# Last norm, residual and output of a hybrid decoder layer, with tokens on the partitions

**Trace summary.** The page is one execution under the profiler, slowest core; times in us unless marked ns, Lnnn a source line. Parts: engine busy times, 40 slices in busy tenths (PEclk is TensorE's granted clock), DMA queues, the critical chain, the costliest instruction groups (busy, mean ns, idle before and its releaser), DMA issues.

```text
span 839.4 us, 11406 instructions; the slowest of 8 cores (833.0 to 839.4 us)
## 1 busy us (share of the span) xinstructions
PE 714.6 (85%) x4472; PEld 434.0 (52%) x4472; DVE 282.6 (34%) x723; ACT 222.5 (27%) x570; POOL 43.6 (5%) x121
## 2 busy tenths in 40 slices
PE   5899999999999999999989899776766666666576
PEld 4697988879797987879354233111211111111123
DVE  6855564746566574645242200000000000000002
ACT  6543444625444452543222110000000000000001
POOL 1120110202010020200100000000000000000000
PEclk9999999999999999999999899999999999999997
DMA  9999966563846656493999999999999999999993
GB/s 279 341 301 346 315 194 224 148 228 117 256 141 175 211 169 206 118 287 121 295 311 334 340 337 331 343 345 344 337 337 344 345 342 330 347 347 343 329 344 137
DMA packets 34522, 231.70 MB, mean 276 GB/s; under 512 B 4653, under 2 KB 5045, under 8 KB 7333
## 3 DMA queue, kind: packets, MB, share of 16 engines
q1 hardware_dynamic: 33013, 227.29, 80.0%
q0 software_dynamic: 1312, 3.65, 3.4%
q10 hardware_dynamic: 144, 0.04, 0.0%
HBM read 228.47 MB, written 2.49 MB: 275 GB/s over the span
## 4 chain that ended last, share of the span: by engine, by line
PE 55%; DMA 38%; ACT 3%; DVE 2%; SPq 1%; issue 1%; ACTq 0%; DVEq 0%
PE psum L842 32%; DMA raw<-in_w_gate_up 24%; DMA raw<-in_w_down 12%; PE psum L846 8%; PE psum L848 7%; PE psum L847 7%; DMA raw<-in_w_in 3%; ACT sg L618 1%; ACT whi L438 1%; SPq L509 1%; SPq L516 0%; PE psum L966 0%; PE psum L1070 0%; PE psum L1058 0%; DVE wlo L444 0%
## 5 line engine op out<-in xcount | busy, mean ns | idle before, releaser
L842 PE MATMUL psum<-raw,u 128*36 128x512 f32 x672 | 158.4, 603 | 64.2 <-DMA raw<-in_w_gate_up 60.9
L846 PE MATMUL psum<-u_hl,whi 128*128 128x276 f32 x512 | 162.5, 317 | 3.0 <-DVE wlo L444 3.0
L848 PE MATMUL psum<-u_hl,wlo 128*128 128x276 f32 x512 | 149.4, 292 | 0.0
L847 PE MATMUL psum<-u_hl,whi 128*128 128x276 f32 x512 | 149.0, 291 | 0.0
L842 PEld LDWEIGHTS psum<-raw,u 128*36 128x36 f32 x672 | 35.8, 113 | 183.6 <-DMA raw<-in_w_gate_up 111.6
L842 PE MATMUL psum<-raw,fh 128*36 128x512 f32 x336 | 80.7, 607 | 29.9 <-DMA raw<-in_w_down 29.9
L846 PEld LDWEIGHTS psum<-u_hl,whi 128*128 128x128 f32 x512 | 98.1, 192 | 12.0 <-issue 6.8
L847 PEld LDWEIGHTS psum<-u_hl,whi 128*128 128x128 f32 x512 | 97.9, 191 | 0.0
L848 PEld LDWEIGHTS psum<-u_hl,wlo 128*128 128x128 f32 x512 | 97.5, 190 | 0.0
L1188 DVE TENSOR_SCALAR gu_rows<-psum,r_ffn 36x512 f32<-36x512 f32 x11 | 8.3, 756 | 237.1 <-PE psum L842 237.1
L444 DVE TENSOR_TENSOR wlo<-raw,whi 128x1024 fp32r<-128x1024 f32 x64 | 79.8, 1254 | 6.5 <-ACT whi L438 6.5
(11 more groups left out here) (253 smaller groups left out, 740.3 us busy)
## 6 DMA issues: line engine op xcount, KB each, us to landing
raw<-in_w_gate_up SPq DMA_DIRECT2D x84, 1024.0 KB, 32.7
raw<-in_w_in SPq DMA_DIRECT2D x64, 1024.0 KB, 8.9
raw<-in_w_down SPq DMA_DIRECT2D x41, 1024.0 KB, 33.3
raw<-in_w_out SPq DMA_DIRECT2D x16, 1024.0 KB, 7.7
raw_states<-in_w_gate_up SPq DMA_DIRECT2D x4, 1024.0 KB, 32.5
x_t<-in_x_t SPq DMA_DIRECT2D x4, 552.0 KB, 8.4
raw_states<-in_w_down SPq DMA_DIRECT2D x2, 1024.0 KB, 35.0
bcast<-gate_rows POOLq DMA_DIRECT2D x7, 202.5 KB, 6.6
```

The costliest lines, as they stand in the source:

```text
L842: return pe.matmul(out, a, b, start=start, stop=stop, skip_group_check=True)
L846: pe.matmul(out, w_high, u_hl[:, k, 0, :], start=start, stop=False)
L847: pe.matmul(out, w_high, u_hl[:, k, 1, :], start=False, stop=False)
L848: return pe.matmul(out, w_low, u_hl[:, k, 0, :], start=False, stop=stop)
```

**Starting point.**

| what | value |
|---|---|
| timed runs, median of 3 | 838.8 us (838.8 to 840.14) |
| profiled execution, its own time | 841.23 us |
| span shown (slowest core, core 7) | 839.4 us |
| spans of the 8 cores | 833.0 to 839.4 us |
| TensorE busy | 714.6 us (85%) |
| VectorE busy | 282.6 us (34%) |
| ScalarE busy | 222.5 us (27%) |
| packets of the weight queue | 227.29 MB, 80.0% of 16 engines' span |
| chain that ended last | PE 55%, DMA 38%, ACT 3%, DVE 2% |
| accumulator read after a Square on ScalarE (36x1) | 0.19 us |

**Reference program.**

```python
def rmsnorm(x, w):
    xf = x.astype(jnp.float32)
    y = xf * lax.rsqrt(jnp.mean(xf * xf, axis=-1, keepdims=True) + EPS)
    return (y * w.astype(jnp.float32)).astype(x.dtype)

    # decoder_layer, after the mixer (D_MODEL 2048, D_FF 5632)
    x = x + rmsnorm(mo, norm_post_mix)
    u = rmsnorm(x, norm_pre_ffn)
    g, up = _split_cols(jnp.einsum('btd,df->btf', u, w_gate_up), (D_FF, D_FF))
    f = jnp.einsum('btf,fd->btd', jax.nn.silu(g) * up, w_down)
    x = x + rmsnorm(f, norm_post_ffn)
```

**Patch.** After FFN unit 5, 16 matmuls against the identity write `x1` with tokens on the partitions into PSUM banks 4 and 5, and ScalarE and VectorE copy it to `x1_rows`; after unit 9 another 16 do so with the norm's weights, into `w_rows`. GpSimd clears the rows between the two halves, and VectorE those of the PSUM banks. The output of `w_down` now fills two banks instead of four. After the last unit ScalarE squares both banks in place with a running sum, one pair of tiny matmuls with `sel` adds the two halves of each token, Ln and Exp follow on one column, VectorE multiplies by `w_rows`, scales and adds `x1_rows`, and four stores on two queues write rows of the output.

```diff
@@ -101,7 +101,8 @@
     cols["cap_own"] = np.concatenate([cap(t, own, False) for t, _, _ in TILE], 1)
     group = np.where(j < OWN_P, 0, np.where(j < OWN, 1, 2))
     cols["group"] = np.stack([group == g for g in range(2)], 1) * 1.0
-    cols["sel"] = ((j[:, None] % LO) == np.arange(HQ)[None, :]) * 1.0
+    pair = np.arange(LO + HQ) % LO
+    cols["sel"] = (((j[:, None] % LO) == pair[None, :]) & (pair[None, :] < HQ)) * 1.0
     at, out, n = {}, [], 0
     for k, v in cols.items():
         at[k] = (n, n + v.shape[1])
...
@@ -349,11 +350,15 @@
         x_ctx.close()
         f_ctx = ExitStack()
         f_ = lambda name, shape, dt=F32: sb(name, shape, dt, f_ctx)
-        y_rows = f_("y_rows", [OWN, D])
+        rows_c = ExitStack()
+        y_rows = sb("y_rows", [OWN, D], F32, rows_c)
+        rows_c.close()
+        x1_rows, w_rows = f_("x1_rows", [LO + OWN, 2, 512]), f_("w_rows", [LO + OWN, 2, 512])
         u2 = f_("u2", [P, KT, OWN])
         gu_rows = f_("gu_rows", [LO + OWN, 2, 512])
         x1, zw, zsq = f_("x1", [P, KT, OWN]), f_("zw", [P, KT, OWN]), f_("zsq", [P, KT, OWN])
         zr, sums, sums2 = f_("zr", [P, OWN]), f_("sums", [P, 2, OWN]), f_("sums2", [P, LO + OWN])
+        y_sum, y_sq = f_("y_sum", [LO + OWN, 2]), f_("y_sq", [LO + OWN, 512])
         fe, fa, fh = f_("fe", [P, 4, OWN]), f_("fa", [P, 4, OWN]), f_("fh", [P, H_ST, 4, OWN])
         raw.append(sb(f"raw{len(raw)}", [P, 2048], F32, f_ctx))
         f_ctx.close()
...
@@ -476,6 +485,8 @@
         weights8 = lambda n: norms[:, n * KT:n * KT + KT].rearrange("p (b k) -> p b k", b=2).unsqueeze(3).to_broadcast([P, 2, 8, OWN])
         each_tile = lambda t: t[:, :].unsqueeze(1).to_broadcast([P, KT, OWN])
         spread = lambda t, n: t.unsqueeze(1).to_broadcast([P, n, OWN])
+
+        ROWS_OF = {6: ("x", x1_rows), 10: ("w", w_rows)}
 
         def down_done(g):
             return U_FF + FF_ORDER.index(("dn", g, 3)) + 1
...
@@ -520,11 +531,11 @@
                 if u == 9:
                     sp.dma_start(joins[:, :, :], A["joins"]).then_inc(joins_in, 16)
 
-            for n, name in enumerate("ab"):
-                need(sp, (e_dve, 0, "y" + name))
-                sp.dma_start(O["y_t"][:, 8 * n:8 * n + 8, :], zw[:, 8 * n:8 * n + 8, :]).then_inc(y_stored, 16)
+            for n in range(2):
+                need(sp, (e_dve, 0, f"y{n}"))
+                sp.dma_start(O["y"][:, 1024 * n:1024 * n + 512], x1_rows[side(0), n, :]).then_inc(y_stored, 16)
             sp.wait_ge(stored, 16 * 2)
-            sp.wait_ge(y_stored, 16 * 2)
+            sp.wait_ge(y_stored, 16 * 4)
 
         @block.gpsimd
         def _(pool):
...
@@ -604,6 +615,11 @@
             pool.memset(sums2[:, OWN:LO], 0.0).then_inc(ffn_pads, 1)
             need(pool, (n_pool, H - 1, "sampq"))
             pool.dma_start(O["conv"], conv_out[:, :, :, :]).then_inc(stored, 16)
+            pool.wait_ge(ffn_pads, 1)
+            need(pool, (o_pe, 0, "sel3"))
+            pool.memset(x1_rows[QUAD:LO, :, :], 0.0).then_inc(*r_pool.step("x"))
+            need(pool, (r_pool, 0, "x"))
+            pool.memset(w_rows[QUAD:LO, :, :], 0.0).then_inc(*r_pool.step("gap"))
 
         @block.scalar
         def _(act):
...
@@ -819,6 +835,9 @@
                     rows = slice(0, LO + OWN)
                     o("ln2", r_ffn[rows, :], psum[rows, 6, 0:1], ACT.Ln, (o_pe, 0, "ss2"), scale=1.0 / KT, bias=eps_c[rows, 0:1])
                     o("r2", r_ffn[rows, :], r_ffn[rows, :], ACT.Exp, scale=-0.5)
+                if i in ROWS_OF:
+                    name, dst = ROWS_OF[i]
+                    runner(r_act, 0)(name, dst[side(0), :, :], psum[side(0), 4:6, :], ACT.Copy, (r_pe, 0, name), (r_pool, 0, "gap"), dep=False)
                 if kind == "gu" and j == 7:
                     act.wait_ge(unit_done, u + 1)
                     runner(f_act, g)("g", gu_rows[side(0), 0, :], psum[side(0), 0, :], ACT.Copy, (f_pe, g - 1, "sel"), (o_act, 0, "r2"), dep=False,
...
@@ -832,9 +851,14 @@
                     s("s", fe[:, :, :], fe[:, :, :], ACT.Exp, scale=-1.0)
 
             e = runner(e_act, 0)
-            squares_of_rows(e, 4, 0, e_pe)
-            e("ln", zr[:, :], psum[:, 2, 0:OWN], ACT.Ln, (e_pe, 0, "ss"), scale=1.0 / KT, bias=eps)
-            e("r", zr[:, :], zr[:, :], ACT.Exp, scale=-0.5)
+            rows = slice(0, LO + OWN)
+            for n in range(2):
+                e(f"sq{n}", y_sq[:, :], psum[rows, 4 + n, :], ACT.Square, (e_bank, 0, f"b{n}"), accum_out=y_sum[:, n:n + 1])
+            e("ln", r_ffn[rows, :], psum[rows, 0, 0:1], ACT.Ln, (e_pe, 0, "ss"), scale=1.0 / D, bias=eps_c[rows, 0:1])
+            e("r", r_ffn[rows, :], r_ffn[rows, :], ACT.Exp, scale=-0.5)
+            for n in range(2):
+                need(act, (e_dve, 0, f"y{n}"))
+                act.dma_start(O["y"][:, 1024 * n + 512:1024 * n + 1024], x1_rows[side(1), n, :]).then_inc(y_stored, 16)
 
         @block.tensor
         def _(pe):
...
@@ -1158,24 +1182,32 @@
                             ins = own_tokens(half, half, u2[:, k, :], u, 1024 * kk + 512 * half, k == 0, k == KT - 1)
                 else:
                     if j == 0:
-                        need(pe, (f_dve, g, "h"))
+                        need(pe, (f_dve, g, "h"), (r_act, 0, "w"), (r_dve, 0, "gap"))
                     for n in range(4):
                         if n and u == UNITS - 1:
                             pe.wait_ge(*arrival(u, n))
-                        ins = own_tokens(n, 4 + n, fh[:, g % H_ST, j, :], u, 512 * n, g == 0 and j == 0, u == UNITS - 1)
-                        if u == UNITS - 1:
-                            ins.then_inc(*e_bank.step(f"b{n}"))
+                        ins = own_tokens(n, 4 + n // 2, fh[:, g % H_ST, j, :], u, 512 * n, g == 0 and j == 0, u == UNITS - 1)
+                        if u == UNITS - 1 and n % 2:
+                            ins.then_inc(*e_bank.step(f"b{n // 2}"))
                 if u < UNITS - 1:
                     ins.then_inc(unit_done, 1)
                 if i == 4:
 
                     need(pe, (o_dve, 0, "sum3"))
                     mm(psum[0:LO + OWN, 6, 0:1], sums2[:, :], mean[:, 0:1]).then_inc(*o_pe.step("ss2"))
+                if i + 1 in ROWS_OF:
+                    name = ROWS_OF[i + 1][0]
+                    need(pe, (o_dve, 0, "xb"), (r_act, 0, "x") if name == "w" else (r_pe, -1, "x"), (r_dve, 0, "x") if name == "w" else (r_pe, -1, "x"))
+                    for k in range(KT):
+                        a = x1[:, k, :] if name == "x" else norms[:, 3 * KT + k:3 * KT + k + 1].to_broadcast([P, OWN])
+                        ins = mm(psum[side(k // 4), 4 + k // 8, (k % 4) * P:(k % 4) * P + P], a, ident)
+                    ins.then_inc(*r_pe.step(name))
                 if i in HIDDEN_AFTER:
                     hidden(HIDDEN_AFTER[i])
-            for n in range(4):
-                to_channels(n, 0, e_pe, e_act, e_dve)
-            mean_square(2, e_pe, e_dve)
+            need(pe, (e_act, 0, "sq1"))
+            for n in range(2):
+                ins = mm(psum[0:LO + OWN, 0, 0:1], C("sel")[0:LO + OWN, 0:LO + OWN], y_sum[:, n:n + 1], n == 0, n == 1)
+            ins.then_inc(*e_pe.step("ss"))
 
         @block.vector
         def _(dve):
...
@@ -1486,6 +1518,14 @@
 
             for i, (kind, g, j) in enumerate(FF_ORDER):
                 u = U_FF + i
+                if i in ROWS_OF:
+                    name, dst = ROWS_OF[i]
+                    s = runner(r_dve, 0)
+                    need(dve, (r_pe, 0, name), (r_pool, 0, "gap"))
+                    s(name, copy, dst[side(1), :, :], psum[side(1), 4:6, :], dep=False)
+                    if name == "w":
+                        need(dve, (r_act, 0, "w"))
+                        s("gap", dve.memset, psum[QUAD:LO, 4:6, :], 0.0, dep=True)
                 if kind == "gu" and j == 7:
                     dve.wait_ge(unit_done, u + 1)
                     need(dve, (f_pe, g - 1, "sel"))
...
@@ -1502,17 +1542,16 @@
                     s("h", tt, fh[:, gg % H_ST, :, :], fa[:, :, :], by_j(3), ALU.mult)
 
             e = runner(e_dve, 0)
-            for n in (1, 3):
-                need(dve, (e_bank, 0, f"b{n}"))
-                e(f"rows{n}", copy, y_rows[:, 512 * n:512 * n + 512], psum[side(n), 4 + n, :], dep=False)
-            squares_and_weights(e, e_act, 0, 3)
+            rows = slice(0, LO + OWN)
+            for n in range(2):
+                need(dve, (e_act, 0, f"sq{n}"), (r_act, 0, "w"))
+                e(f"fw{n}", tt, w_rows[:, n, :], psum[rows, 4 + n, :], w_rows[:, n, :], ALU.mult, dep=False)
             need(dve, (e_act, 0, "r"))
-            for n, name in enumerate("ab"):
-                e("zr" + name, tt, half(zw, n), half(zw, n), half_tile(zr), ALU.mult, dep=False)
-                e("y" + name, tt, half(zw, n), half(zw, n), half(x1, n), ALU.add)
-
-
-OUTPUTS = {"y_t": (P, KT, OWN), "states": (P, H, CNS), "p_states": (P, H, CNS), "conv": (P, 3, H, 2 * HALO), "m": (H, 2)}
+            for n in range(2):
```

(18 more changed lines are left out.)

**Effect.** Faster: a run takes 0.5% less time than it did.

The changed kernel took 835.32 us (median of 6 runs, 835.0 to 836.7), against 840.1 us for the kernel before (median of 6, 838.8 to 841.42, the three runs quoted at the start among them). The medians differ by 4.8 us. The ratio is 0.995 with a 95% interval of 0.994 to 0.996, which is 4.2 us, between 3.4 and 5.0. The forecast was 833.4 us with a range up to 835.2.

The account below looks back on a forecast made before the run. The weight stream was taken to set the pace through the FFN, and a serial chain the end. Chain 3.7 us instead of 9.1, stores unchanged at 2.2 us: 838.8 - 5.4 = 833.4 us, range 832.0 to 835.2.

Parts of the forecast that it names:

- Early work is free: Early FFN: 32 added TensorE instructions twice, each time 1.7 to 4.2 us, shorten the weight queue's 33 us lead, not empty it.
- Length of the new chain: Last big matmul to last VectorE result, after the change: Square 1.0, tiny matmuls 0.7, Ln and Exp 0.6, VectorE 1.4; 3.7 us.
- Length of the old chain: Before the change, from the last big matmul at 828.06 us to the last VectorE result at 837.19: 9.13 us.
- The stores: After the last VectorE result: same bytes in 36 long rows on two queues, store and end left at 2.2 us.
- The sum: Tail after the last big matmul: 3.7 us instead of 9.1, so 5.4 us less.

Follow-up runs that it names:

- another kernel: The kernel before with only the early FFN work added, its tables unused and the old tail kept: 840.02 us against 839.72 us, ratio 1.0006.
- two stores: The changed kernel with two stores instead of four, one per queue, each 36 rows of two 2 KB pieces: 840.5 us, kernel before 841.77 us on that chip.

**Why the forecast had the right sign and missed its range.**

**The main cause.** The kernel takes 835.3 instead of 840.1 us (ratio 0.994 to 0.996) because the serial chain after the last matmul of the FFN is shorter: 16 turning matmuls with the copies around them, the sums over channels and the second pair of VectorE steps are gone, and the chain takes 3.28 us where it took 7.94 us (medians of eight cores). Of those 4.66 us the stores at the end give back 0.85 us. Adding only the early work of the change to the kernel before, with its old tail, changed nothing (840.02 against 839.72 us, ratio 0.9991 to 1.0021), so the gain comes from the tail.

**Early work is free: right.** The prediction held that some microseconds more on TensorE at the start of the FFN only shorten the lead of the weight stream, which has about 33 us of transfers issued ahead. The added matmuls took 2.4 us each time, inside the 1.7 to 4.2 us of the prediction (its lower bound, a quarter of a 512-column instruction, is 1.8 us by the row that it names: 3.64 / 16 / 4 x 32), the DMA engines stayed at 0.99 of full over them, and with the early work alone the last big matmul ended no later (827.20 us at the latest, before 828.06).

**Length of the new chain: right, a little too long.** It was put at 3.7 us and is 3.28 us, the same on all cores within 0.03 us. The pair of tiny matmuls with its hand-offs took 0.6 us for 0.7, and Square with its accumulator read 0.75 us for 1.0.

**Length of the old chain: read from one core only.** 9.13 us was core 7's, the slowest core of that execution. On the others it was 7.72 to 8.74 us. Most of the difference, 1.2 of 1.4 us between cores 1 and 7, is in the turning matmuls (3.76 and 4.93 us): on core 7 TensorE's granted clock averaged 0.79 and then 0.50 of full speed over the tail (0.50 is 1.2 GHz), on core 1 it was 1.00 over them. The metric is the slowest of eight cores, and that is a different core each time; a term from one core's slow clock overstates the expected gain by up to 1.2 us. The new chain hardly uses TensorE and took 3.26 to 3.29 us on every core.

**The stores: this is the step that failed.** The prediction left the last 2.2 us, from the last VectorE result to the end, as they were, since the same bytes are stored. They became 3.07 us (median; 3.36 us on core 7), 0.85 us more, for two reasons.

The larger one, about 0.5 us: the last store packet came 1.92 us after the last result instead of 1.43 us. A store of 36 rows runs on 12 of the 16 DMA engines, which shows in the packets of a queue (36 of data and 12 that close it) and in the busy share, 0.62 to 0.66 where the store from 128 partitions reached 0.93. By the Trainium skill, "DMA: Bandwidth & Descriptors", section "Why a DMA increments its semaphore by 16 and not by 1", a copy takes the largest number of engines up to 16 that divides the slowest dimension on both sides; for 36 that is 12, and for 32, 48 and 128 it is 16. The traces agree: 12 closing packets with 36 rows, 16 with 32 and with 48. What counts is the packets of the busiest engine, shown by changing the rows: with 32 rows in a store (2 packets on it) the last packet came at 1.57 us, with 36 rows (3 packets) at 1.92 us, and with 48 rows, a third more bytes but also 3 packets, at 1.97 us. The remaining 0.14 us, from 1.57 to 1.43 us, may be a later start, which was not tested by itself: the first result that can be stored now comes 0.66 us before the last one, where it was 0.86 us.

The smaller one, about 0.3 us: from the last store packet to the end of the span it took 1.12 us instead of 0.82 us. With all four stores on one queue it was 0.79 us again, but the last packet then came at 2.19 us, so the sum hardly moved (2.97 us). In this time the changed kernel has one packet of 8 KB on an instruction queue, and neither the kernel before nor the one with a single queue has it. Its cause stays open, as no run changed it alone.

**The sum.** Forecast 5.4 us less. On core 7 it was 5.85 us less in the chain and 1.15 us more in the stores, 4.70 us; on the median core 4.66 - 0.85 = 3.81 us. The timed medians differ by 4.8 us and the ratio says 4.2 us (3.4 to 5.0). One profiled execution per kernel does not give this closer: with the old tail in another kernel the median chain was 8.44 and not 7.94 us.

The measured 835.32 us lies 0.12 us above the range and 1.9 us above the forecast. Without the 0.85 us of the stores it would have been 834.5 us, inside the range (an estimate). The baseline was off as well: the kernel before measured 838.8 us in its first three runs and 840.1 us over six, and the same forecast counted from 840.1 us would have been 834.7 us. The range was too narrow for a baseline known from three runs that spread by 1.3 us. The 0.4 us by which the new chain was shorter than forecast worked the other way.

**What to carry to other kernels.**

In this kernel, which streams weights, the serial chain after the last byte set the gain, and work could be moved out of it into the stream for nothing, as the stream kept its lead. When a change turns the layout of what is stored, price the store again: find how many engines its row count gives and how many packets fall on the busiest one. Here 32 rows beat 36, while 48 rows cost the same as 36 and carried a third more bytes. Read a tail on all cores and take the median before it goes into a sum; one core's clock moved this one by 1.2 us.

**What the runs showed of the hardware that was not expected.**

- Four stores of 36 rows of 2 KB, on 12 engines, take as long as four of 48 rows, on 16: the last packet came 1.92 and 1.97 us after the last result, with 32 rows 1.57 us.
- The time from the last store packet to the end of the span was 0.77 to 0.86 us on every core of the kernels without a packet on the instruction queue in it (before, one queue, two stores), and 0.79 to 1.27 us in those with one.
- A store whose rows are two pieces of 2 KB each took 0.95 to 0.96 us to issue on SyncE and 1.34 to 1.69 us on ScalarE, where a plain store of 36 rows took 0.32 to 0.43 us on SyncE and 0.32 to 0.65 us on ScalarE; with it the end grew from 3.07 to 4.39 us.
- TensorE's clock fell from 1.00 to 0.50 on some cores and not on others while 16 turning matmuls ran after the last big ones, and stretched the same chain from 7.72 to 9.13 us.
